# Changing the order in which score and state products are added into one PSUM bank of a gated linear attention

## What was changed

The score products and the state products of a unit change places. The wait for the masked scores now stands ahead of all products of the unit, and for each of the two heads one score product comes first and the two state products follow it. The score product of the first head now opens the bank's accumulation and the last state product closes it. The products, their operands and the bank are the same.

```diff
--- before.py
+++ after.py
@@ -1161,18 +1161,17 @@
                 if y + 1 < len(work):
                     inside(d, y + 1)
                 opening(ob)
+                pe.wait_ge("gmask", l, d, i, par)
                 for j in range(2):
+                    h = 2 * j + par
+                    pe.matmul(P[ob][:, 128 * j:128 * j + 128], H.GV[:, i, 128 * h:128 * h + 128],
+                              H.GS[y % 2][:, 128 * j:128 * j + 128], j == 0, False)
                     for z in range(2):
                         c = 2 * i + z
                         n = order.index(c)
                         pe.wait_ge("state", l, d, j, n)
-                        pe.matmul(P[ob][:, 128 * j + 64 * z:128 * j + 64 * z + 64], H.STT[b0:b0 + 64, j, n, :],
-                                  H.QD[b0:b0 + 64, j, 64 * c:64 * c + 64], j == 0 and z == 0, False)
-                pe.wait_ge("gmask", l, d, i, par)
-                for j in range(2):
-                    h = 2 * j + par
-                    ins = pe.matmul(P[ob][:, 128 * j:128 * j + 128], H.GV[:, i, 128 * h:128 * h + 128],
-                                    H.GS[y % 2][:, 128 * j:128 * j + 128], False, j == 1)
+                        ins = pe.matmul(P[ob][:, 128 * j + 64 * z:128 * j + 64 * z + 64], H.STT[b0:b0 + 64, j, n, :],
+                                        H.QD[b0:b0 + 64, j, 64 * c:64 * c + 64], False, j == 1 and z == 1)
                 ins.then_inc("gout", l, d, i, par)
                 free[ob] = [("gsum", l, d, i, par)]
```

## What the kernel has to compute

```python
def step(s, blk):
    qc, kc, vc, gc = blk
    cum = jnp.cumsum(gc, axis=-2)
    cum_last = cum[..., -1:, :]
    q_dec = qc * jnp.exp(cum)
    k_inv = kc * jnp.exp(-cum)
    k_end = kc * jnp.exp(cum_last - cum)
    scores = jnp.where(mask, jnp.einsum('bhtd,bhsd->bhts', q_dec, k_inv), 0.0)
    o = jnp.einsum('bhts,bhsv->bhtv', scores, vc) + jnp.einsum('bhtd,bhdv->bhtv', q_dec, s)
    s_new = jnp.exp(cum_last[..., 0, :])[..., :, None] * s + jnp.einsum('bhsd,bhsv->bhdv', k_end, vc)
    return s_new, o
```

## Baseline

| | before |
|---|---|
| median of 3 runs, us | 3689.61 (3683.86 to 3698.21) |
| the profiled execution, us | 3689.61 |
| its span in the profile, us | 3687.8 |
| TensorE matmuls busy | 3484.7 us, 94% |
| VectorE busy | 2034.5 us, 55% |
| ScalarE busy | 1192.8 us, 32% |
| share of the chain that ended last | TensorE 87%, VectorE 8%, issue 2% |
| mean granted TensorE clock | 0.958 |

### Profiler output for the unedited kernel

The page is one execution under the profiler, slowest core; times in us unless marked ns, Lnnn a source line. Parts: engine busy times, 40 slices in busy tenths (PEclk is TensorE's granted clock), DMA queues, the critical chain, the costliest instruction groups (busy, mean ns, idle before and its releaser), DMA issues.

```text
span 3687.8 us, 42191 instructions
## 1 busy us (share of the span) xinstructions
PE 3484.7 (94%) x17456; PEld 2769.8 (75%) x17456; DVE 2034.5 (55%) x3741; ACT 1192.8 (32%) x1993; POOL 213.2 (6%) x302
## 2 busy tenths in 40 slices
PE   7989999999989999998999879999998998879998
PEld 6647688887867688887986557888886885558886
DVE  5564588887554578884126765333335236663444
ACT  5353432225353422223112233332223212234332
POOL 0200000001140000000000001000001000000000
PEclk9999999999889999999999869999999998789999
DMA  5302244433202154443210011112122220113331
GB/s 167 107 21 82 69 153 156 158 128 97 64 26 80 46 171 160 152 145 126 83 58 28 26 50 57 58 59 67 58 69 86 100 69 18 40 46 103 92 98 62
DMA packets 214108, 317.01 MB, mean 86 GB/s; under 512 B 5304, under 2 KB 162618, under 8 KB 212636
## 3 DMA queue, kind: packets, MB, share of 16 engines
q1 hardware_dynamic: 198108, 243.00, 20.6%
q0 software_dynamic: 15808, 71.31, 5.7%
HBM read 300.66 MB, written 14.49 MB: 85 GB/s over the span
## 4 chain that ended last, share of the span: by engine, by line
PE 87%; DVE 8%; issue 2%; ACT 2%; DMA 1%; POOL 0%; SPq 0%; DVEq 0%; ACTq 0%; POOLq 0%
PE ps L94 86%; DVE t L115 3%; DVE t L107 2%; ACT t L100 2%; PE ps L97 1%; DVE t L111 0%; DVE t L112 0%; DVE ps L115 0%; DVE t L121 0%; DMA t<-gates_away 0%; DVE t L118 0%; DVE ps L107 0%; DVE t L125 0%; DMA t<-in_mem 0%; ACT L100 0%
## 5 line engine op out<-in xcount | busy, mean ns | idle before, releaser
L94 PE MATMUL ps<-t,t 128*128 128x512 f32 (+5 forms) x17040 | 3425.6, 366 | 176.4 <-DVE t L107 67.9
L94 PEld LDWEIGHTS ps<-t,t 128*128 128x128 f32 (+3 forms) x17040 | 2716.5, 191 | 859.5 <-issue 168.8
L100 ACT ACTIVATE t<-t 128x1024 fp32r<-128x1024 f32 (+4 forms) x1134 | 804.6, 746 | 1283.9 <-PE ps L94 909.8
L107 DVE TENSOR_TENSOR t<-t,t 128x1024 fp32r<-128x1024 f32 (+5 forms) x850 | 756.0, 918 | 589.7 <-ACT t L100 573.7
L100 ACT ACTIVATE t<-ps 128x512 f32<-128x512 f32 (+7 forms) x442 | 222.1, 529 | 819.0 <-PE ps L94 768.4
L115 DVE SCALAR_TENSOR_TENSOR t<-t,t,t 128x256 f32<-128x256 f32 (+3 forms) x927 | 437.7, 534 | 14.0 <-ACT t L100 7.3
L107 DVE TENSOR_TENSOR t<-ps,t 128x512 f32<-128x512 f32 (+4 forms) x293 | 188.6, 661 | 211.3 <-PE ps L94 141.6
L115 DVE SCALAR_TENSOR_TENSOR t<-ps,t,t 128x512 f32<-128x512 f32 (+1 forms) x228 | 139.8, 662 | 280.7 <-PE ps L94 260.6
L107 POOL TENSOR_TENSOR t<-t,t 128x64 f32<-128x64 f32 (+1 forms) x196 | 129.8, 689 | 1591.3 <-ACT t L100 1588.3
L118 DVE COPY t<-ps 128x256 f32<-128x256 f32 (+3 forms) x162 | 73.1, 479 | 268.7 <-PE ps L94 249.2
L100 ACT ACTIVATE t<-t,t 128x512 fp32r<-128x512 f32 (+3 forms) x160 | 96.1, 603 | 203.2 <-DVE t L107 127.9
(11 more groups left out here) (33 smaller groups left out, 296.2 us busy)
## 6 DMA issues: line engine op xcount, KB each, us to landing
t<-in_w_ff SPq DMA_DIRECT2D x64, 1024.0 KB, 5.4
t<-in_w_mlp SPq DMA_DIRECT2D x64, 1024.0 KB, 5.6
t<-in_ada_w POOLq DMA_DIRECT2D x48, 1024.0 KB, 5.9
t<-in_w_in SPq DMA_DIRECT2D x30, 1024.0 KB, 5.3
t<-in_w_qkv_o SPq DMA_DIRECT2D x12, 1024.0 KB, 5.1
t<-in_w_mem_kv SPq DMA_DIRECT2D x8, 1024.0 KB, 6.2
t<-in_w_mem_q SPq DMA_DIRECT2D x8, 1024.0 KB, 5.1
t<-in_w_mem_o SPq DMA_DIRECT2D x8, 1024.0 KB, 5.1
```

The source lines that it names most:

```text
L94: return Issued(self, self.e and self.e.matmul(o, l, r, start=start, stop=stop, skip_group_check=True))
L100: return Issued(self, self.e and self.e.activation(o, i, f, **kw))
L107: return Issued(self, self.e and self.e.tensor_tensor(o, a, b, op))
```

## Measured

The kernel now needs 1.2% more time.

The changed kernel takes 3731.62 us (3716.24 to 3734.69) against 3689.61 before, each the median of 5 runs: a ratio of 1.0116, 95% interval 1.0097 to 1.0136, so 42 us slower. The profiled execution spans 3736.6 us, 48.8 us more than the one before.

A forecast was written before the change was run, and what follows sets the result against it. The prediction took TensorE and VectorE to hold each other up in turn in the GLA stretches, neither setting the pace. First-unit mask waits of at most 2.9 us, partly absorbed, counted 1.5 us, giving 3691 us, range 3682 to 3701.

The forecast's parts named there:

- the change removes no product: GLA stretches: 192 state records and the score records remain, at 0.18 us and 0.20 us each; only a wait moves.
- The counter-case: TensorE, each unit: three more 64/128-row weight changes break load overlap; 11 us at 0.09 us each, about 3703 us; slower: 0.12.
- Nothing waits for the mask except in first units, 2.9 us at most: First unit of each direction, two layers: products start 0.73 us later, 4 x 0.73 = 2.9 us; elsewhere the mask is ready.
- Some of it is absorbed: A few units on, TensorE waits longer for VectorE (2.44 us), absorbing some of the 2.9 us; 1.5 us counted.
- TensorE and VectorE hold each other up in turn: GLA stretches: neither engine alone sets the pace, so a moved wait costs or gains only where it ends last.

## Afterwards

### Why the prediction was wrong

The prediction was no change: 3691 us, with a range of 3682 to 3701. A unit here is one step of the gated linear attention (GLA) on TensorE, 16 matmul records: four raw scores of the next unit and eight state products, whose weights take 64 of the array's 128 rows, and four score products, which take all 128. The 40 units lie in two stretches of the kernel, one for each layer.

**The main cause.** The new order makes the same matmul records dearer on TensorE, and most of that reaches the end. A unit rose from 1.59 to 2.64 us at the same full clock. Two runs show it from both sides. The first keeps the old order of states before scores, but reorders the units so that in 28 of the 40 raw scores and states share the same 64 rows, and lets states and scores alternate: a unit took 2.36 us and the kernel 3716.73 us against 3689.11, 1.0071 (1.0049 to 1.0093), about 27 us. The second keeps the change's order and its early wait for the mask, but sends the next raw scores behind the first score product, beside states: a unit took 1.96 us and the kernel 3710.58 us against 3689.11, 1.0055 (1.0035 to 1.0076), so about half of the loss was gone. The mask wait moved alone gave 1.0019 (1.0003 to 1.0034).

**The step that failed first: "the change removes no product", so the records keep their price.** The prediction took 0.18 us for each state record and 0.20 us for each score record as fixed and in series. (Of the 144 records behind the second mean, 96 are score records: 24 units of four.) Two things were hidden in those means.

- Overlap. Before, the four raw-score records of the next unit ran on one half of the array's rows beside the state records on the other half: the records started 0.01 to 0.16 us apart, in turn. A score product over all 128 rows between them ended that. With only this overlap taken away, by the order of units, a unit took 2.03 us instead of 1.59. The Trainium skill, in "TensorEngine Tiling (Array Packing)", Key Properties, says that different tiles can load weights and multiply in parallel; the trace agrees, with the four raw-score records hidden beside eight state records.
- Changes of height. Between records of the same height a start follows the last by 0.11 us; at a change from 64 to 128 rows or back by 0.20, and the start behind it by 0.16 to 0.21. Two more changes in a unit, alone, made it 1.97 us instead of 1.59. The same section of the Trainium skill says that a change of tiling mode drains TensorE; the later starts agree with that, but the ends of matmul records are modelled, so the trace does not show the array empty.

**The counter-case had the right mechanism and half its size.** As the strongest way to a slower kernel the prediction named three more changes between 64-row and 128-row weights in a unit, which break the overlap of weight load and matmul, at 0.09 us each, for 3703 us, or 3714 at a full state record each. The trace bears the mechanism out: in a unit at full clock, before and after, the weight load of a record behind a change starts 0.001 to 0.002 us ahead of the record, and 0.05 to 0.11 us ahead where the height stays. Measured, two more changes cost 0.37 us, 0.19 each, and there are four more, counting the one to the 128-row record behind the unit. The lost overlap, 0.43 us per unit, was not in it at all; nor was the clock.

**The clock was left out of the sum.** In the profiled pair the two GLA stretches grew by 46.2 us. TensorE's work, reduced to full clock, grew from 170.7 to 199.8 us: 29 us. Its busy time at half clock grew from 109.4 to 182.1 us; each such us does the work of 0.545 us, by one unit at the two clocks, so 72.7 x 0.455 = 33 us. Idle time fell by 16 us. 29 + 33 - 16 = 46. So the direct array work is less than half of the sum, and more time at half clock adds as much again. That this goes with the time is seen within one kernel too: over 38 executions of the changed kernel, a line through span against time at half clock (327 to 420 us in a whole execution) rises by 0.35 us for each us. Their median is 373 us; two sets of executions of the kernel before have 302 and 310. At 0.35 us each, that difference is worth 22 to 25 of the 42 us, an estimate.

What brings the clock down for longer is not settled. Each run has its median time at half clock in a whole execution, with that of the kernel before on the same chip in brackets. The alternation alone with states first had 303 us (302), the lost overlap alone 310 (302), and both together 353 (310). The mask wait alone had 318 (302), and scores first with the array work as before 326 (302). The change with its raw scores sent later had 341 (310). Either half of the change goes with some of it, single executions of one kernel vary by more than most of these differences (264 to 355 us before), and no run held the clock fixed.

**"Nothing waits for the mask except in first units, 2.9 us at most" was nearly right for the wait, not for the order.** In the first forward unit TensorE waited 0.9 us longer for the mask (0.73 forecast), and with the wait alone moved idle time was unchanged (47.6 against 47.3 us). But with the scores first, both array costs avoided by sending the next raw scores between scores and states, the kernel still took 3702.05 us against 3684.55, 1.0040 (1.0022 to 1.0059), with 55.1 us idle against 47.3. The raw scores leave later there, and 8 of the 13.7 us added in its profiled execution lie outside the GLA stretches, where half clock took 25 us more. So this is no clean measure of the order in the change, and that 1.0040 and the 1.0071 of the array costs together come near the 1.0116 measured shows nothing by itself.

**"Some of it is absorbed" was right, but it was little.** Idle time in front of TensorE's matmuls in these stretches fell from 47.3 to 31.3 us. That is also why the lost overlap alone, 9.4 us of work, moved the kernel by a ratio of only 1.0017. The prediction held that TensorE and VectorE hold each other up in turn and neither sets the pace. But TensorE was busy in 220.5 of 267.8 us before and in 282.7 of 314.0 after, so most of what was added to it reached the end.

### What to carry to other kernels

Before reordering matmuls, list the row height and the row half of each, in order: here records on disjoint halves next to each other ran at the same time (0.43 us a unit), and each change of height delayed the starts behind it (0.19 us each). Means of a group hide both; the starts of the records of one unit show them. Added work on TensorE can also come with more time at half clock: in the profiles here work and half clock together came to between 0.9 times the work alone (the lost overlap) and 2.1 times (the change).

### What the runs showed of the hardware that was not expected

- Records of disjoint 64-row halves start out of the order of the program: in the unit before, the first two state records started 0.013 and 0.173 us after the first raw-score record, and the second raw-score record, which the program issues ahead of both, at 0.213 us. The third, of the second raw-score matmul, started at 0.325 us, behind three state records. The Trainium skill, in "TensorE: Matmul & The Clock Gate", Part 2, says that matmuls stay in program order; across the two halves the starts here do not, and the measurement decides.
- In the first GLA stretch the granted clock was 0.76 of full speed before, with TensorE busy 128.08 of 151.25 us, and 0.66 after, with 171.57 of 186.78. A busy TensorE did not keep its higher level there.
